# A shorter queue of gathers in the last batch, and the result in two token halves

**Profile.** The page is one execution under the profiler, slowest core; times in us unless marked ns, Lnnn a source line. Parts: engine busy times, 40 slices in busy tenths (PEclk is TensorE's granted clock), DMA queues, the critical chain, the costliest instruction groups (busy, mean ns, idle before and its releaser), DMA issues.

```text
span 378.5 us, 3682 instructions; the slowest of 8 cores (372.2 to 378.5 us)
## 1 busy us (share of the span) xinstructions
PE 248.7 (66%) x1250; PEld 115.8 (31%) x1250; DVE 223.6 (59%) x516; ACT 109.8 (29%) x176; POOL 136.9 (36%) x132
## 2 busy tenths in 40 slices
PE   8899999999999798493742803706307308128076
PEld 3585555555634466371100201101001002001031
DVE  1696597959898637339746068572289470560550
ACT  4752589596589303145100001100001100000000
POOL 0000000000000002745467656676574775665640
PEclk9999999999999999766775855866956857857779
DMA  6999999999999999999999999999999999999992
GB/s 109 351 317 329 338 324 316 331 319 281 278 328 330 334 345 306 300 301 318 319 279 312 301 319 311 316 323 318 326 327 307 329 305 332 316 318 288 289 371 81
DMA packets 32584, 115.85 MB, mean 306 GB/s; under 512 B 3626, under 2 KB 3884, under 8 KB 32434
## 3 DMA queue, kind: packets, MB, share of 16 engines
q0 software_dynamic: 18432, 67.12, 55.4%
q1 hardware_dynamic: 14132, 48.49, 40.0%
HBM read 115.33 MB, written 0.26 MB: 305 GB/s over the span
## 4 chain that ended last, share of the span: by engine, by line
DMA 36%; PE 35%; issue 12%; POOL 10%; ACT 5%; DVE 3%; POOLq 0%; DVEq 0%; ACTq 0%
DMA ring<-v_emb,expert 10%; DMA rows_in<-u_emb,expert 8%; PE bank L1187 7%; PE bank L1209 6%; DMA rows_early<-v_emb,expert 6%; DMA rows_early<-u_emb,expert 4%; POOL rows_in L442 4%; DMA rows_rout<-u_emb,expert 4%; PE bank L1163 3%; DMA ring<-u_emb,expert 3%; PE bank L1432 3%; PE bank L1328 3%; POOL ring L442 3%; PE bank L1232 2%; POOL rows_early L442 2%
## 5 line engine op out<-in xcount | busy, mean ns | idle before, releaser
L442 POOL DMA_INDIRECT rows_in<-u_emb,expert x21 | 19.8, 945 | 158.7 <-DVE expert L1018 148.8
L1432 PE MATMUL bank<-ring,w_sel 128*64 128x512 f32 x100 | 32.3, 787 | 46.8 <-DVE w_sel L1120 26.0
L1106 DVE CUSTOM_DVE_ANT_0 ring<-ring,x_wide 128x1024 f32<-128x1024 f32 x26 | 31.9, 1225 | 48.2 <-DMA ring<-u_emb,expert 33.6
L622 ACT ACTIVATE acts<-dots 128x8 f32<-128x8 f32 x8 | 1.7, 209 | 157.0 <-DVEq L1109 157.0
L1432 PE MATMUL bank<-rows_early,w_sel 128*64 128x512 f32 x64 | 22.8, 834 | 33.1 <-DVE w_sel L1120 27.6
L1432 PE MATMUL bank<-rows_in,w_sel 128*64 128x512 f32 x76 | 23.0, 737 | 23.4 <-DVE w_sel L1120 21.5
L442 POOL DMA_INDIRECT ring<-v_emb,expert x25 | 29.9, 1195 | 10.6 <-issue 7.8
L1106 DVE CUSTOM_DVE_ANT_0 rows_in<-rows_in,x_wide 128x1024 f32<-128x1024 f32 x21 | 25.2, 1223 | 10.3 <-DMA rows_in<-u_emb,expert 10.0
L442 POOL DMA_INDIRECT ring<-u_emb,expert x26 | 24.4, 938 | 18.9 <-issue 9.4
L1432 PEld LDWEIGHTS bank<-ring,w_sel 128*64 128x64 f32 x100 | 7.8, 173 | 71.9 <-DVE w_sel L1120 28.5
L1209 PE MATMUL bank<-ring,xg_near 128*64 128x512 f32 x128 | 29.2, 598 | 0.0
(11 more groups left out here) (269 smaller groups left out, 467.3 us busy)
## 6 DMA issues: line engine op xcount, KB each, us to landing
ring<-slabs SPq DMA_DIRECT2D x75, 512.0 KB, 16.2
rows_early<-slabs SPq DMA_DIRECT2D x8, 512.0 KB, 11.2
ib<-x_t SPq DMA_DIRECT2D x8, 256.0 KB, 8.7
keys<-sub_keys SPq DMA_DIRECT2D x1, 1024.0 KB, 12.1
gw<-gates_w SPq DMA_DIRECT2D x1, 512.0 KB, 17.0
rows_wide<-slabs SPq DMA_DIRECT2D x1, 512.0 KB, 8.9
ring<-u_emb,expert POOLq DMA_INDIRECT x26
ring<-v_emb,expert POOLq DMA_INDIRECT x25
```

Source lines behind the costliest of these rows:

```text
L442: pool.indirect_dma_start(rows_of(i), None, (u_emb, v_emb)[table], bass.IndirectOffsetOnAxis(expert[:, r, GROUPS * h2 + g:GROUPS * h2 + g ...
L622: a(acts[:, batch % 2, :], dots[:, batch % 2, :], ACT.Gelu_apprx_tanh).then_inc(acts_ready, 1)
L1106: v.tensor_tensor_reduce(slot, slot, x_wide[:], 1.0, 0.0, ALU.mult, ALU.add, dots[:, batch % 2, g:g + 1]).then_inc(dot_done, 1)
L1432: last = mm(bank[OUT_BANK][OWN * h:OWN * (h + 1), :], w_sel[:, batch % 2, g, :], rows_of(i)[:, HALF * h:HALF * (h + 1)], start=(batch == 0 ...
```

**Old kernel.**

| What | Value |
| --- | --- |
| Time, median of 3 runs | 379.29 us (378.64 to 382.07) |
| Span of the profiled execution, slowest core (3) | 378.5 us |
| Spans of the 8 cores in it | 372.2 to 378.5 us |
| TensorE busy | 248.7 us (66%) |
| VectorE busy | 223.6 us (59%) |
| GpSimd busy | 136.9 us (36%) |
| Gathers (queue 0) | 67.12 MB, 55.4% of 16 DMA engines' span |
| Slabs and other plain transfers (queue 1) | 48.49 MB, 40.0% |
| HBM traffic over the span | 305 GB/s |
| Store of the result, issue to landing | 2.1 us |

**Computes.**

```python
def peer_ffn(xn, w_q, b_q, sub_keys, u_emb, v_emb):
    ...   # expert, gates: the 16 best of 128 x 128 for each token and each of 8 heads
    def block(args):
        xb, eb, gb = args
        u = jnp.take(u_emb, eb, axis=0)
        act = jax.nn.gelu(jnp.einsum('td,thkd->thk', xb, u).astype(jnp.float32))
        vsel = jnp.take(v_emb, eb, axis=0)
        return jnp.einsum('thk,thkd->td', (gb * act).astype(vsel.dtype), vsel)
...
h = h + peer_ffn(hn, ...)
```

**Patch.** In the last batch each gather, of both tables, also waits for the gather four places ahead of it to land in full. The last group's matmuls signal after each half of the output partitions (the text calls them token halves; the halves are partitions 0 to 63 and 64 to 127), and VectorE adds and SyncE stores each half by itself.

```diff
+LAST_LANES = 4
...
+        last_half = sem("last_half")
...
-            sp.wait_ge(out_ready, 1)
-            sp.dma_start(out, hn[:]).then_inc(out_stored, 16)
-            sp.wait_ge(out_stored, 16)
+            for h in range(2):
+                at = slice(OWN * h, OWN * (h + 1))
+                sp.wait_ge(out_ready, h + 1)
+                sp.dma_start(out[at, :], hn[at, :]).then_inc(out_stored, 16)
+            sp.wait_ge(out_stored, 32)
...
                         if i >= LANES:
 
                             pool.wait_ge(*landed(i - LANES))
+                        if batch == 2 * ROUNDS - 1:
+
+                            pool.wait_ge(*landed(i - LAST_LANES))
                         pool.indirect_dma_start(
...
-            dve.wait_ge(v_done, 2 * ROUNDS * GROUPS)
-            v.tensor_tensor(hn[:], h1[:], bank[OUT_BANK][:], ALU.add).then_inc(out_ready, 1)
+            for h in range(2):
+                at = slice(OWN * h, OWN * (h + 1))
+                dve.wait_ge(last_half, h + 1)
+                v.tensor_tensor(hn[at, :], h1[at, :], bank[OUT_BANK][at, :], ALU.add).then_inc(out_ready, 1)
...
-                    last.then_inc(v_done, 1)
+                        if batch == 2 * ROUNDS - 1 and g == GROUPS - 1:
+                            last.then_inc(last_half, 1)
+                    if (batch, g) != (2 * ROUNDS - 1, GROUPS - 1):
+                        last.then_inc(v_done, 1)
```

**Estimate beforehand.** The prediction took the last batch to be bound by its gathers, with the DMA engines fully busy. From 379.3 us it took 1.9 us for the ragged end and nothing for the halves: 377.4 us, between 373.5 and 382 us.

**Effect.** Slower: a run takes 1.5% more time than it did.

The change made the kernel slower: 384.65 us (median of 6 runs, 383.63 to 392.63) against 379.77 us (median of 6, 378.64 to 382.07). The ratio is 1.0146, with a 95% interval from 1.0119 to 1.0172, which is 4.5 to 6.5 us. In the profiled execution the cores took 378.4 to 382.7 us, where they had taken 372.2 to 378.5 us.

What follows compares the result with a forecast made beforehand.

Steps and rivals of the forecast that it cites:

- The step that failed: Ragged end of the last batch's gathers: evenly spread it ends at 370.4 us, not 374.2; half of 3.8 us taken, 1.9 us.
- The second term: Two halves at the kernel's end: gain nothing; second addition ends about 0.15 us later, the half-size store gives about that back.
- The smaller store: Last store, half the size: gives back about the 0.15 us by which the second addition ends later.
- the ways to slower: Last batch, strongest way: four gathers leave engines dry, 260 instead of 310 GB/s, 384.5 us; slower by over 1% had chance 0.17.
- The row it leaned on: Profile stretch 344 to 350 us with eight gathers outstanding: engines partly ran dry, share 0.89, 260 GB/s.

**Why the prediction was wrong.**

The prediction was 377.4 us, 1.9 us faster, with a range from 373.5 to 382 us. The kernel took 384.65 us against 379.77, a ratio of 1.0146.

**The main cause.** In the last batch, cutting the gathers outstanding from eight to four left DMA engines without work. The sixteen gathers of that batch took 31.9 us with the change and 26.6 us before, and 30.9 us with the added wait alone and the end of the kernel before, where cores 0 to 3 took 4.2 us more than with the kernel before on the same chip; a depth of six gave 29.1 us and a depth of two 46.5 us. On the slowest core the DMA share fell to 0.45 and 0.47 from 340 to 350 us and to 0.72 from 355 to 360, in a stage that waits for these transfers. All eight cores lost it at the same time: their share from 340 to 350 us was 0.35 to 0.70, and had been 0.91 to 1.00.

**How it comes about.** The wait counts a gather as landed when the last of its sixteen parts is there. With eight outstanding the first and the last part of a gather lay 5.2 us apart on the average of the kernel before's last batch, and 5.5 to 6.0 us in the eight gathers just ahead of that batch in the changed kernel, which is more than three gathers at 1.65 us. The engines ahead were that far into the queue. A queue of four, counted from the slowest, leaves them dry: on one core the first engine was through with the last issued gather at 339.6 us, and the next was issued at 341.0 us and its first part landed at 344.7 us. On this the Trainium skill, page "DMA: Bandwidth & Descriptors", section "Why a DMA increments its semaphore by 16 and not by 1", says that the engines of one DMA finish independently and that only the full 16 means that all data landed; the trace agrees, with parts 5 to 6 us apart. That part of the price is paid at the start. Four also lost 1.5 to 2.1 us in each eight gathers after it, when the parts were only 1.7 us apart: four gathers are 6.6 us of data at 1.65 us, and from a landing to the first part of the gather it released 4.2 to 5.3 us passed, which with the 1.7 us makes an estimated 6 to 7 us.

**The step that failed.** The prediction took it that evening out the end is a gain: the share dropped to 0.29 and 0.05 in the last 4 us, 3.8 us would be won if the work were evenly spread, and half of that was taken. The evening out came as forecast: the parts of a gather lay 1.7 us apart in the changed batch, those of the last gather 1.1 to 1.4 us instead of 2.2 to 6.2. But the idle engines' bandwidth went mostly to nobody. They had to stand idle from the start of the batch, in all cores together, and that took 5.3 us of landings where 1.9 us were to be won. With the wait on the last eight gathers alone these eight took 14.9 us instead of 12.4, and the sixteen ahead of them gained 0.3 us, which is within the scatter of the cores: the engines that were catching up gave back next to nothing.

**The second term, 0 us for the two halves, measured 0.9 us.** The prediction let the passes of the first half end 0.55 us before the rest. They don't; the last group's four passes on one core (start us, us):

```
377.563  0.643    first half
377.570  0.643    second half
378.043  0.592    first half
378.050  0.592    second half
```

Each half has one pass in either pair, and the two of a pair run side by side, so both halves are ready together: the two signals to VectorE came 0.04 us apart, at 378.65 and 378.69 us. The profile gives each pass the form 128*64. The Trainium skill, page "TensorEngine Tiling (Array Packing)", section "Key Properties", says that different tiles can execute in parallel; the trace agrees, with starts 7 ns apart. An addition of 64 partitions takes 0.68 us and one of 128 takes 0.69 us, as forecast, so the second addition follows the first instead of overlapping the matmuls: 0.71 us more. The smaller store gave nothing back; its landing took 2.3 us after its issue against 2.1. With the halves put in alone, the time from the last group's first pass to the end was 5.2 us, without them 4.3 us. The forecast had the second addition end only 0.15 us later than the whole one; it ended 0.7 us later.

**What was right.** Of the ways to slower, the prediction named the one that came: four gathers don't cover the way from a landing to the next gather's data, the batch runs at 260 instead of 310 GB/s, and the kernel takes 384.5 us. The sixteen gathers of 8.4 MB in 31.9 us are 263 GB/s. The mechanism stood there, with a chance of 0.17 for slower; the sign was the matter of weighing it. That its 384.5 us is so close to the measured 384.65 is in part luck: it had 5.2 us for the gathers, which lost 4.3 to 5.3, and nothing for the halves, which cost 0.9. The row it leaned on was weak evidence. The share of 0.89 from 344 to 350 us with eight outstanding, read as engines running dry for want of depth, comes with a pause of GpSimd, which on that core issued nothing between these two gathers, 4.4 us apart:

```profile
338.81 0.94 POOL L442 DMA_INDIRECT ring<-u_emb,expert  x1 [0.99 <-DMA ring<-v_emb,expert]
343.21 0.94 POOL L442 DMA_INDIRECT ring<-u_emb,expert  x1 [3.46 <-issue]
```

The eight cores of the kernel before had shares of 0.91 to 1.00 from 340 to 350 us, through that pause.

**The sum as measured.** 4.3 to 5.3 us for the last sixteen gathers and 0.9 us for the halves make 5.2 to 6.2 us; the ratio's interval is 4.5 to 6.5 us.

**What stays open.** How much of the loss at the start of the batch comes from drawing the engines together and how much from a pause of the issuing engine that falls just there (below) is separated only roughly. With four outstanding from one batch earlier on, away from the pause, the first eight gathers lost 1.8 us; where the narrowing and the pause came together, in the change and with the wait alone, they lost 2.9 to 3.4 us, all against the mean of seven cores of the two kernels with eight outstanding throughout. So the two together cost some 1 to 1.5 us more, with a scatter of about 1 us between cores, and a loss of about 2 us in each eight gathers is there without them. A run that waits only for the first part of the fourth gather ahead would tell whether the word "in full" is the cause; it wasn't tried.

**What to carry to other kernels.**

Before a queue of transfers is shortened, compare its depth in microseconds with two things: the time from one landing to the first landed part of the transfer that it releases (4 to 5 us here), and the distance between the first and the last part of one transfer (5 to 7 us here). Eight gathers of 1.65 us, 13.2 us, cover their sum of 9 to 12 us, six with 9.9 us no longer surely do, and four don't. This is an estimate made after the runs; it puts them in the right order, and no run has tested it elsewhere. A ragged end of a few microseconds is the visible end of slack that keeps every engine busy until then, and taking the slack away cost more here than the end was worth. Splitting the last operation pays only where its input is ready in two steps: look whether the passes run one after another or side by side, and remember that the addition on half the partitions took the full time here (0.68 and 0.69 us).

**What the runs showed of the hardware that was not expected.**

**A pause of the issuing engine at one fixed gather.** Where nothing else holds it, GpSimd issues a gather 0.76 to 0.79 us after the landing it waited for. Gather 113, the second of the last batch, came 3.34 to 3.37 us after it on every core whose marks are complete from gather 96 on, in the kernel before and in all seven others, with eight, six, four and two outstanding alike. In the timeline of after, core 6:

```profile
341.04 0.93 POOL L449 DMA_INDIRECT ring<-u_emb,expert  x1 [7.01 <-PE bank L1441]
...
344.91 0.94 POOL L449 DMA_INDIRECT ring<-u_emb,expert  x1 [2.94 <-PE bank L1441]
```

Gather 109, for which gather 113 waited, had landed in full at 341.5 us. The profile names a matmul as the releaser; the slot that gather 113 writes was read by a matmul of three batches earlier, so it wasn't that. What held it isn't shown. It fits that the `u` half of the last batch is slower than the `v` half in every kernel with that wait on both halves or on none (13.9 against 12.7 us before), and that a short queue shows such a pause while a long one hides most of it: on the same core 6 no DMA engine was busy from 345.0 to 346.5 us with four outstanding, and the share over this pause was 0.91 to 1.12 in the kernel before.

**The last passes at half the clock.** With two outstanding TensorE's granted clock was 0.91 from 370 to 380 us, 0.60 from 380 to 390, where it was busy for 5.95 us, and 0.50, the lower of the two levels, from 390 to 400; the last four passes took 2.02 us. In the changed kernel, with the clock at 1.00, they took 1.13 us. So 0.9 of the 21 us of that run are TensorE's.
